# Value gather ahead of row gather in each place of GpSimd's order

## What was changed

In each place the value gather is issued first and the row gather behind it. What each gather waits for, the buffers, the indices, and the order of the other engines stay the same. In the few places that also gather rows or values for the sample tokens, those gathers go directly ahead of the gather of their own table, as before.

```diff
                 for k in range(TOPK if n <= ITERS else LAG):
+                    m, i = divmod(TOPK * (n - 1) + k - LAG, TOPK)
+                    if m in range(ITERS):
+                        if i == 0:
+                            pool.wait_ge(idxv_ok, m // 2 + 1)
+                        if m == SAMPLE_SUMS_AT - 1 and i % 8 == 0:
+                            for b in range(i // 2, i // 2 + 4):
+                                gather_v(v_sample(b), idxT[:, FIRST + b:FIRST + b + 1])
+                        g = tokens_of(m % 2 * TOPK + i)
+                        gather_v(v_number(m, i), idxV[m // 2 % 4][:, g:g + 1])
                     if n == SAMPLE_DOTS_AT and k % 2 == 0:
                         gather_u(u_sample(k // 2), idxT[:, FIRST + k // 2:FIRST + k // 2 + 1])
                     if n + 1 < ITERS:
                         gather_u(u_number(n + 1, k), idx[:, (n + 1) % AHEAD, k:k + 1])
-                    m, i = divmod(TOPK * (n - 1) + k - LAG, TOPK)
-                    if m not in range(ITERS):
-                        continue
-                    if i == 0:
-                        pool.wait_ge(idxv_ok, m // 2 + 1)
-                    if m == SAMPLE_SUMS_AT - 1 and i % 8 == 0:
-                        for b in range(i // 2, i // 2 + 4):
-                            gather_v(v_sample(b), idxT[:, FIRST + b:FIRST + b + 1])
-                    g = tokens_of(m % 2 * TOPK + i)
-                    gather_v(v_number(m, i), idxV[m // 2 % 4][:, g:g + 1])
```

## The computation

```python
def _peer(x, w_q, keys, u_tab, v_tab):
    ...
    def block(xb):
        q = (xb @ w_q).reshape(blk, PEER_HEADS, 2, half).astype(jnp.float32)
        ...
        s = jnp.einsum('thpd,hpnd->thpn', q, keys_f)
        s1, i1 = lax.top_k(s[:, :, 0], PEER_TOPK)
        s2, i2 = lax.top_k(s[:, :, 1], PEER_TOPK)
        ...
        idx = e1 * PEER_NKEYS + e2
        gate = jax.nn.softmax(sc, axis=-1)
        h = jax.nn.gelu(jnp.einsum('thkd,td->thk', u_tab[idx], xb).astype(jnp.float32))
        w = (gate * h).astype(xb.dtype)
        return jnp.einsum('thk,thkd->td', w, v_tab[idx])
```

## Baseline

| | |
|---|---|
| time, median of 3 runs | 2020.96 us (2015.82 to 2023.34) |
| profiled execution | 2021.2 us, span 2019.3 us |
| PE busy | 1446.2 us (72%) |
| VectorE (DVE) busy | 1166.3 us (58%) |
| GpSimd (POOL) busy | 988.1 us (49%) |
| read from HBM | 664.48 MB, 333 GB/s over the span |
| row gathers, `L696` | 512, 949 ns busy each |
| value gathers, `L705` | 512, 948 ns busy each |

### Its profile

One profiled execution on the slowest core, in us unless ns is written; L12 is line 12 of the kernel. 1 busy time (PEld: TensorE's weight loads), 2 busy tenths in 40 slices (PEclk: granted clock), 3 DMA queues, 4 the chain that ended last, 5 costly groups with the idle time before them and its releaser, 6 DMA issues.

```text
span 2019.3 us, 19839 instructions
## 1 busy us (share of the span) xinstructions
PE 1446.2 (72%) x6728; PEld 898.5 (44%) x6728; DVE 1166.3 (58%) x2991; ACT 405.1 (20%) x829; POOL 988.1 (49%) x1052
## 2 busy tenths in 40 slices
PE   8999998989878889898948864442633336464566
PEld 7888877764644456565615531120300002220113
DVE  1110227775776666756785657667768676665511
ACT  2311202322322221421112221111312110211010
POOL 0000003355555556555665666655566566656651
PEclk9999999998978898999969985676765665686678
DMA  7336544899999999999998999999799999989993
GB/s 285 121 137 232 187 164 160 327 388 404 366 340 411 413 411 409 386 410 412 381 410 318 411 401 408 378 342 358 275 358 371 346 365 352 361 316 369 369 341 142
DMA packets 171889, 673.22 MB, mean 333 GB/s; under 512 B 19423, under 2 KB 22623, under 8 KB 157966
## 3 DMA queue, kind: packets, MB, share of 16 engines
q0 software_dynamic: 149760, 545.33, 70.1%
q1 hardware_dynamic: 22030, 126.63, 16.5%
HBM read 664.48 MB, written 7.41 MB: 333 GB/s over the span
## 4 chain that ended last, share of the span: by engine, by line
PE 35%; DVE 24%; issue 15%; DMA 11%; POOL 9%; another core or an unknown queue 5%; ACT 1%; SPq 0%; DVEq 0%; POOLq 0%; PEld 0%; PEldq 0%
PE PJ L1497 13%; DVE at L1259 10%; DMA at<-in_v_tab,idxV 7%; PE Y L1547 5%; POOL at L705 5%; PE PJ L1389 4%; DMA at<-in_u_tab,idx 4%; PE PJ L1373 4%; PE PJ L1396 4%; POOL at L696 4%; DVE at L1187 1%; DVE at L1228 1%; DVE at L1231 1%; DVE inds L1186 1%
## 5 line engine op out<-in xcount | busy, mean ns | idle before, releaser
L696 POOL DMA_INDIRECT at<-in_u_tab,idx x512 | 486.0, 949 | 594.9 <-DVEq L1242 321.3
L1259 DVE CUSTOM_DVE_ANT_0 at<-at,XD 128x1024 f32<-128x1024 f32 x512 | 612.3, 1215 | 158.7 <-DMA at<-in_u_tab,idx 128.7
L705 POOL DMA_INDIRECT at<-in_v_tab,idxV x512 | 485.6, 948 | 392.4 <-PE Y L1547 162.7
L1547 PE MATMUL Y<-at,at 128*32 128x512 f32 x2048 | 356.1, 792 | 328.5 <-DMA at<-in_v_tab,idxV 225.8
L1497 PE MATMUL PJ<-at,at 128*128 128x256 f32 (+1 forms) x1792 | 415.3, 391 | 15.8 <-issue 9.5
L1497 PEld LDWEIGHTS PJ<-at,at 128*128 128x128 f32 x1792 | 342.5, 194 | 93.8 <-issue 30.0
L1547 PEld LDWEIGHTS Y<-at,at 128*32 128x32 f32 x2048 | 73.7, 130 | 528.5 <-issue 515.0
L1389 PE MATMUL PJ<-at,at 128*128 128x256 f32 (+2 forms) x960 | 226.1, 393 | 13.5 <-issue 7.3
L1389 PEld LDWEIGHTS PJ<-at,at 128*128 128x128 f32 (+2 forms) x960 | 169.9, 180 | 72.7 <-issue 23.6
L1373 PE MATMUL PJ<-at,at 128*128 128x256 f32 (+1 forms) x640 | 146.3, 388 | 0.0
L1373 PEld LDWEIGHTS PJ<-at,at 128*128 128x128 f32 (+1 forms) x640 | 110.0, 174 | 39.3 <-issue 11.8
(11 more groups left out here) (213 smaller groups left out, 1328.3 us busy)
## 6 DMA issues: line engine op xcount, KB each, us to landing
at<-in_w_blk SPq DMA_DIRECT2D x72, 1024.0 KB
at<-in_w_q SPq DMA_DIRECT2D x16, 1024.0 KB, 5.9
at<-in_w_o SPq DMA_DIRECT2D x8, 1024.0 KB, 7.0
at<-in_u_tab,idx POOLq DMA_INDIRECT x512
at<-in_v_tab,idxV POOLq DMA_INDIRECT x512
at<-in_state SPq DMA_DIRECT2D x4, 1024.0 KB
out_st_s<-at SPq DMA_DIRECT2D x4, 1024.0 KB
at<-in_w_pg SPq DMA_DIRECT2D x2, 2048.0 KB
```

The lines of the kernel that those rows point to most:

```text
L696: pool.indirect_dma_start(ubuf[slot], None, u_tab, bass.IndirectOffsetOnAxis(rows_of, 0)).then_inc(u_in[slot], 16)
L705: pool.indirect_dma_start(vbuf[slot], None, v_tab, bass.IndirectOffsetOnAxis(rows_of, 0)).then_inc(v_in[slot], 16)
L1259: v.tensor_tensor_reduce(out=t, in0=t, in1=XD[:, :], scale=1.0, scalar=0.0, op0=ALU.mult, op1=ALU.add, accum_out=hraw[:, n % 2, k:k + 1]). ...
L1547: last = mm(Y[32 * c:32 * c + 32, s, :], wpadV[d // PAIR % 2][:, g, :], vbuf[slot][:, 512 * s:512 * s + 512], start=False, stop=final)
```

## Forecast, written ahead of the run

The prediction took GpSimd's one queue of gathers as the bound, with the DMA engines close to full. From 2021 us, minus 11 and plus 15 gave 2025, said as 2024 us, no change; range 2002 to 2048 us.

## Timing with the edit

The kernel now needs 1.4% more time.

| | before | after |
|---|---|---|
| time, median of 10 runs each | 2022.67 us (2015.59 to 2032.35) | 2049.71 us (2042.62 to 2060.12) |
| ratio, with 95% interval | | 1.0135 (1.0104 to 1.0167) |
| profiled execution, span | 2019.3 us | 2051.3 us |
| PE, VectorE, GpSimd busy | 1446.2, 1166.3, 988.1 us | 1447.6, 1166.2, 990.6 us |
| DMA rate, mean over the span | 333 GB/s | 328 GB/s |

The account below looks back on a forecast made before the run.

Parts of the forecast that it names:

- a gain of 11 us at GpSimd's waits for VectorE: At 92 row-gather waits for VectorE, one value gather more is out before the queue stops; at most 113 us, one tenth kept.
- a loss of 15 us at its waits for TensorE: At 50 value-gather waits for TensorE, one row gather more is stuck behind; at most 62 us, one quarter kept.
- most of both terms: DMA engines, busy 1.02 of one stretch and 0.90 of a slack one, should swallow most of the 113 us gain and 62 us loss.
- its strongest slower way: Half of 50 TensorE waits starve VectorE one more issue, delaying TensorE's sums: +31 us, 2052 us; any slower result had chance 0.33.
- the wait of 7.31 us at 1221 us: Example for the harm in GpSimd's queue: the row gather at 1222.67 us was stuck behind this wait.
- In-order issue: In GpSimd's one queue, a row gather is stuck behind a waiting value gather; one issue is 1.23 us.

## Looking back

### Why the prediction was wrong

The prediction had the kernel at 2024 us, no change, from a gain of 11 us at GpSimd's waits for VectorE and a loss of 15 us at its waits for TensorE. It came to 2049.71 us against 2022.67 us, ratio 1.0135 (1.0104 to 1.0167).

**The main cause.** Up to the values of step 13 each value gather is asked one issue earlier than before, and the first of each four then still finds its buffer held by TensorE's sums, which keep their place; the row gathers all stand one issue later behind it. The order changed for these values alone gave the loss, ratio 1.0171 (1.0090 to 1.0252); changed only behind them it gave 1.0014 (0.9980 to 1.0047). In the stretch from row gather 16 to 240 the value gathers' waits went from 99.5 to 141.1 us, the row gathers' waits fell from 108.3 to 81.1 us only, and the stretch grew from 720.9 to 748.5 us. With GpSimd's changed order kept and TensorE's sums put one place earlier in the plan, the waits went back to 96.6 and 102.5 us and the loss was gone, ratio 0.9979 (0.9941 to 1.0018). So the loss hangs on how three streams (rows, values, sums) stand to each other, with no instruction added. One control is missing: the sums one place earlier under the old order. Without it, it is not ruled out that earlier sums save time in any order and only cover the loss; that the waits went back to their old sizes speaks against this.

**The step that failed: most of both terms "should vanish, as the DMA engines are busy for 1.02" and 0.90 of two stretches.** On this ground the prediction kept one tenth of a gain of at most 113 us and one quarter of a loss of at most 62 us. The busy share of the DMA engines was taken as a limit that would swallow both terms. It was none: in the stretch the share fell from 0.99 to 0.96 and the rate from 390 to 376 GB/s, and moving only the value gathers that hardly ever wait made the kernel faster, 0.9960 (0.9939 to 0.9980). By these rates the stretch moved 281 MB in both kernels: a share near 1 says that little can be gained, and not that a late request costs nothing. Neither term vanished. Over the whole kernel the waits for TensorE and those without an owner at the value gathers grew by 46 us together (162.7 + 93.2 to 219.7 + 82.6), where the sum had +15; the waits at the row gathers for VectorE fell by 32 us, where the sum had -11. The net of these waits is 14 us; some 8 us more stand at the row gathers as waits without a releaser (133.4 to 141.4 us).

**The loss was not confined to GpSimd.** VectorE has the same 503 us of work in both stretches, and its waits there rose from 200 to 229 us, as much as the whole loss. Those for TensorE's results rose from 58.4 to 82.5 us and those for ScalarE from 18.6 to 33.8 us. At the dots, before and then after:

```profile
DVE at L1259 <- DMA at<-in_u_tab,idx: 35.4, 26, 2.8
DVE at L1259 <- issue: 9.6, 15, 1.3
```

```profile
DVE at L1258 <- DMA at<-in_u_tab,idx: 37.2, 25, 2.7
DVE at L1258 <- issue: 22.4, 21, 7.5
```

The waits put down to the rows' data hardly grew (35.4 to 37.2 us); those without a named owner grew from 9.6 to 22.4 us. The waits of TensorE in the stretch show the other side; before, then after (the largest of them, and those at the projections that changed):

```profile
PE Y L1547 <- DMA at<-in_v_tab,idxV: 31.6, 11, 6.3
PE Y L1547 <- issue: 28.9, 10, 11.6
PE PJ L1497 <- issue: 7.9, 3, 3.7
```

```profile
PE Y L1546 <- DMA at<-in_v_tab,idxV: 31.5, 7, 14.6
PE PJ L1496 <- issue: 12.7, 10, 3.7
PE Y L1546 <- issue: 12.2, 7, 5.0
PE PJ L1372 <- issue: 7.8, 8, 1.6
PE PJ L1388 <- issue: 6.4, 6, 1.8
PE PJ L1388 <- DVE at L1165: 5.1, 1, 5.1
PE PJ L1496 <- DVE at L1136: 4.4, 1, 4.4
```

All of TensorE's waits at the sums fall from 60.5 to 43.7 us, though those put down to the values' data do not (31.6 and 31.5 us). It loses more ahead of the projections (all matmuls into the result banks `PJ`), where all its waits rise from 32.7 to 65.6 us: 24.8 us of the rise have no named owner, and 7.2 us are waits for VectorE to free the result banks (as at `L1165` and `L1136`). In the run with the old order and the sums one place later, TensorE's waits ahead of the projections were as long, 61.2 us, but those at the sums fell to 32.4 us, and there was no loss. TensorE and VectorE walk the same plan and wait for each other. That a row which comes late to VectorE comes back as a late projection, a late sum and a late value buffer would explain the loss; the trace does not show its first link, since the waits for the rows' data hardly grew.

The prediction had such a chain as its strongest slower way: half of the 50 waits for TensorE hold up VectorE and then the sums, +31 us without any gain, 2052 us. That this is near the measured time is in part luck: GpSimd's waits moved by +46 and -32 us, and not by +31 us and nothing.

**The second half.** There nine value buffers make the second of each four wait, and its 34 waits took 116.5 us before and 118.5 us after. The prediction spread both terms over the whole kernel, and the wait of 7.31 us at 1221 us, from which it read the harm, lies in this half, where the move cost nothing that could be measured. The profile before had a sign that the halves differ, in the windows: TensorE was busy 175 of 200 us from 600 to 800 us, and 76 of 200 us from 1400 to 1600 us.

**In-order issue.** That a row gather stands behind a value gather that waits was read rightly. The Trainium skill, page "PSUM — Partial Sum Buffer", section "Engine vs sequencer instructions", says that GpSimd's queue is strict FIFO. The trace agrees: the value gather at 890.72 us had waited 4.80 us, and the row gather behind it followed 1.24 us after.

```profile
884.99 0.93 POOL L696 DMA_INDIRECT at<-in_u_tab,idx  x1 [0.30 <-issue]
890.72 0.94 POOL L705 DMA_INDIRECT at<-in_v_tab,idxV  x1 [4.80 <-PE Y L1546]
891.96 0.94 POOL L696 DMA_INDIRECT at<-in_u_tab,idx  x1 [0.30 <-issue]
```

**What stays open.** The sizes do not add. Moving only the gathers that wait gave a ratio of 1.0049 (1.0024 to 1.0075), about 10 us; moving only the free ones gave 0.9960, about 8 us less; both give 27 us. Nor is a longer wait at the value gather a loss by itself: with the old order and the sums one place later that wait was 122.3 us in the stretch, the row gathers' waits fell to 68.7 us with it, and the kernel was faster, 0.9940 (0.9905 to 0.9975). Nor does it suffice to count how far a row stands behind the gather that waits. Counted from the release that ends a wait, the row of the next place left one issue of 1.24 us after the gather that had waited; it leaves two issues after that in each of the two partial orders that were run with only the waiting or only the free gathers moved, and three with all moved. But the two partial orders, with the same count, came out slower and faster, and the changed order with the sums one place earlier has three issues and no loss. Why the fall of the row gathers' waits makes up for the longer value waits in some of these orders and not in others is not shown. TensorE's work in the stretch was also 9.5 us longer (620.8 to 630.3 us) at a granted clock of 0.88 against 0.89 of full speed (means over times at 2.4 and at 1.2 GHz); how much of the loss that is, or whether it follows from the waits, was not taken apart.

### To carry to other kernels

In a queue that is served in order, look up which of the queued items ever waits, and in which stage: here it was one in four, another one in each half, and moving it alone cost 0.5% where moving the other three alone saved 0.4%. A high busy share of the DMA engines does not prove that a reordering can't cost: see whether the engines that free the buffers are themselves at work or waiting for the data (here the loss fell where TensorE was busy for 86% of the time, and none was measured in the later half). When streams are shifted against each other, try to shift the consumer with the producer, as the sums here, before judging the order.

### What was not expected of the hardware

Nothing of the chip itself; a free gather of 128 rows of 4 KB followed the last after 1.24 us in both orders, whichever table came first. What surprised was the spread between profiles: the same order of the same stretch took 735.9 us in one kernel and, on another chip, 727.5 us in another, so that a split of a few microseconds between stages should not rest on one profile.
